# Residual additions of a two-layer diffusion backbone: odd tiles moved from VectorE to GpSimd

**Profile.** How to read it: one execution, slowest core, us unless ns; L and a number is a source line. 1 busy time by engine, 2 the same in 40 slices (tenths; PEclk the granted TensorE clock), 3 DMA queues, 4 the chain that set the end, 5 groups by cost and what they waited for, 6 DMA issues and landing times.

```text
span 3229.1 us, 50926 instructions
## 1 busy us (share of the span) xinstructions
PE 2962.0 (92%) x21012; PEld 2805.4 (87%) x21012; DVE 955.7 (30%) x1578; ACT 572.8 (18%) x970; POOL 1360.4 (42%) x1556
## 2 busy tenths in 40 slices
PE   6999999799888899999979999997988887999996
PEld 3999999698888799999969999997988886999996
DVE  3110111625455531111141101116246465210112
ACT  2000001312213420000130000013132135100011
POOL 1445445343322345544524454453333223555553
PEclk8999999899899899999989999998998998999998
DMA  6332332211012111233213323322111021112211
GB/s 264 130 126 89 131 130 85 92 68 45 32 40 92 53 53 66 78 128 130 98 66 130 118 97 130 126 81 88 55 45 45 27 105 40 65 62 88 78 58 59
DMA packets 46369, 281.85 MB, mean 87 GB/s; under 512 B 5088, under 2 KB 10720, under 8 KB 20512
## 3 DMA queue, kind: packets, MB, share of 16 engines
q1 hardware_dynamic: 39024, 259.43, 22.2%
q10 hardware_dynamic: 7216, 20.60, 1.7%
HBM read 270.04 MB, written 9.97 MB: 87 GB/s over the span
## 4 chain that ended last, share of the span: by engine, by line
PE 85%; DVE 7%; ACT 3%; issue 2%; DMA 1%; DVEq 0%; POOL 0%; ACTq 0%; SPq 0%
PE ps L527 26%; PE ps L529 25%; PE ps L528 25%; ACT rstd L970 2%; PE ps L753 1%; DVE rstd L1399 1%; PE ps L716 1%; PE ps L696 1%; PE ps L559 1%; ACT arena L970 1%; PE ps L736 1%; DVE arena L1387 1%; DMA first_raw<-in_w_mod 1%; DVE arena L1363 1%; PE ps L548 1%
## 5 line engine op out<-in xcount | busy, mean ns | idle before, releaser
L477 POOL TENSOR_SCALAR wsplit<-raw 128x512 fp32r<-128x512 f32 (+2 forms) x776 | 445.4, 601 | 1828.8 <-issue 788.7
L527 PE MATMUL ps<-h,wsplit 128*128 128x320 f32 (+1 forms) x3488 | 1105.9, 317 | 76.2 <-DVE rstd L1399 32.4
L528 PE MATMUL ps<-h,wsplit 128*128 128x320 f32 (+1 forms) x3488 | 1086.5, 312 | 0.0
L529 PE MATMUL ps<-h,wsplit 128*128 128x320 f32 (+1 forms) x3488 | 1086.3, 311 | 0.0
L482 POOL TENSOR_TENSOR wsplit<-raw,wsplit 128x512 fp32r<-128x512 f32 (+2 forms) x776 | 921.4, 1218 | 0.0
L527 PEld LDWEIGHTS ps<-h,wsplit 128*128 128x128 f32 (+1 forms) x3488 | 662.6, 190 | 115.8 <-DVE rstd L1399 57.5
L528 PEld LDWEIGHTS ps<-h,wsplit 128*128 128x128 f32 (+1 forms) x3488 | 662.9, 190 | 0.0
L529 PEld LDWEIGHTS ps<-h,wsplit 128*128 128x128 f32 (+1 forms) x3488 | 662.0, 190 | 0.0
L527 PE MATMUL ps<-hidden,wsplit 128*128 128x320 f32 x1408 | 435.8, 310 | 3.6 <-issue 3.6
L529 PE MATMUL ps<-hidden,wsplit 128*128 128x320 f32 x1408 | 435.1, 309 | 0.0
L528 PE MATMUL ps<-hidden,wsplit 128*128 128x320 f32 x1408 | 435.0, 309 | 0.0
(11 more groups left out here) (172 smaller groups left out, 2415.8 us busy)
## 6 DMA issues: line engine op xcount, KB each, us to landing
raw<-in_w SPq DMA_DIRECT2D x88, 1024.0 KB, 6.3
raw<-in_w_mod SPq DMA_DIRECT2D x60, 1024.0 KB, 4.9
raw<-in_w SPq DMA_DIRECT2D x64, 704.0 KB, 4.0
raw<-in_w_in SPq DMA_DIRECT2D x30, 1024.0 KB, 4.8
first_raw<-in_w_mod SPq DMA_DIRECT2D x12, 1024.0 KB, 4.9
raw<-in_w_out SPq DMA_DIRECT2D x8, 768.0 KB, 4.3
spill<-xT ACTq DMA_DIRECT2D x2, 2560.0 KB, 7.6
xT<-spill ACTq DMA_DIRECT2D x2, 2560.0 KB, 9.4
```

The costliest lines, as they stand in the source:

```text
L477: nc.gpsimd.tensor_scalar(w[:, 0, at], src[:, at], 1.0, 1.0, ALU.mult, ALU.mult)\
L527: mm(out, w[0], x[0], start=first, stop=False)
L528: mm(out, w[0], x[1], start=False, stop=False)
L529: return mm(out, w[1], x[0], start=False, stop=last)
```

**Starting point.**

| | us |
|---|---|
| median of 3 runs | 3232.61 |
| lowest and highest run | 3231.38, 3233.64 |
| span of the profiled execution | 3229.1 |
| TensorE busy in it | 2962.0 (92%) |
| GpSimd busy in it | 1360.4 (42%) |
| VectorE busy in it | 955.7 (30%) |
| ScalarE busy in it | 572.8 (18%) |

**Task.**

```python
def half_ffn(x, j, s):
    h = modulate(rmsnorm(x, g[2 * s]), mod[:, 3 * s], mod[:, 3 * s + 1])
    y = swiglu(h, p['ffn_w1'][l, j], p['ffn_w3'][l, j], p['ffn_w2'][l, j])
    return x + 0.5 * mod[:, 3 * s + 2][:, None] * rmsnorm(y, g[2 * s + 1])
```

**Modification.** GpSimd gets a function `residual(s, sig)` that adds the odd tiles (1, 3, 5, 7) of a block's result to the residual, each after VectorE's multiplication of that tile; VectorE keeps the even ones. GpSimd's adds count on a semaphore of their own, `x_pool`, and ScalarE waits for that one before an odd tile and for `x_ready` before an even one. GpSimd calls `residual` at a fixed place in its sequence of splits: after the split of the first unit of the token mixing's projection (block 0), after the first two units of the second feed-forward block (block 1), after the first two units of layer 1 (block 2 of layer 0), and at the end of the program (block 2 of layer 1).

```diff
+                    def residual(s, sig):
+
+                        for k in range(1, KT, 2):
+                            pool.wait_ge(sig.y_norm, KT * s + k + 1)
+                            nc.gpsimd.tensor_tensor(xT[:, k, :], xT[:, k, :], yT[:, k, :], ALU.add)\
+                                .then_inc(sig.x_pool, 1)
+
                     for s in (0, 2):
                         for grp in range(2):
...
                             for u in range(2):
                                 split(n + u * step, SLOT_W)
+                            if s and grp == 0:
+                                residual(1, sig)
+                            elif l and grp == 0:
+                                residual(2, signals[l - 1])
                             with pool.Fori(0, (GF_T - 3) // 2) as i:
...
                             split(U_GATES, KT * 96)
                             for q in range(15):
                                 split(U_C + q, SLOT_W)
+                                if q == 0:
+                                    residual(0, sig)
...
                             split(U_O2, SLOT_W)
+                    if l + 1 == DEPTH:
+                        residual(2, sig)
...
                             if v % 2 == 0:
-                                if v:
-                                    act.wait_ge(sig.x_ready, KT * (v // 2 - 1) + k + 1)
-                                elif l:
-                                    act.wait_ge(signals[l - 1].x_ready, 2 * KT + k + 1)
+                                if v or l:
+                                    of, r = (sig, v // 2 - 1) if v else (signals[l - 1], 2)
+                                    if k % 2:
+                                        act.wait_ge(of.x_pool, KT // 2 * r + k // 2 + 1)
+                                    else:
+                                        act.wait_ge(of.x_ready, KT // 2 * r + k // 2 + 1)
                                 last = fn(yT[:, k, :], xT[:, k, :], ACT.Square)
...
-                            if k:
+                            if k % 2:
                                 dve.wait_ge(sig.y_norm, KT * s + k)
                                 V.tensor_tensor(xT[:, k - 1, :], xT[:, k - 1, :], yT[:, k - 1, :], ALU.add)\
                                     .then_inc(sig.x_ready, 1)
```

More of the change, by code:

```diff
@@ L165, in __init__ @@
         self.x_ready = new(f"x_ready{l}")
+        self.x_pool = new(f"x_pool{l}")
         self.asp_done = new(f"asp_done{l}")
```

**After the run.** New time over old: 1.008, so slower.

The changed kernel takes 3256.71 us (median of 4 runs, 3256.20 to 3257.79) against 3231.99 us (4 runs, 3226.97 to 3233.64): ratio 1.008, 95% interval 1.0068 to 1.0092. It is slower by about 25 us.

What follows compares the result with a forecast made beforehand. The prediction took the serial chain between blocks, where TensorE waits, as the bound. From 3232.6 us it added 2.5 us for five ordinary handovers and 10 us for the layer boundary: about 3245 us, range 3233 to 3256 us.

Steps and rivals of the forecast that it cites:

- both mechanisms: VectorE and GpSimd disturbing each other at ordinary handovers, plus 2.5 us; GpSimd's adds behind a late split at the layer boundary, plus 10 us.
- half a microsecond for each ordinary handover: At each of five ordinary handovers, a loss of 0.5 us was put between free running and full exclusion.
- 1.9 us gained if the engines ran freely: At a handover, four adds of 2.9 us leave VectorE, but GpSimd's last add ends about 0.9 us later.
- 3.9 us lost if they excluded each other: At a handover, twelve instructions of 0.74 us and four of 1.7 us make 15.7 us instead of 11.8 us.
- the term of 2.5 us: Loss at the five ordinary handovers together, 0.5 us each.
- The 1.7 us: Estimated time of one GpSimd add of 640 columns, from 5.42 us for its subtraction of four of 512 columns.
- The layer boundary: Between the layers, GpSimd's adds wait behind the second weight unit's split: 12 us later, 2.5 us given back, net plus 10 us.
- the term for the sums: At the layer boundary, last square and sum near 1670.5 us, after four adds ending near 1668 us.

**Why the prediction was wrong.**

The prediction was 3245 us (3233 to 3256); measured were 3256.71 us. The direction and the places were right, and both mechanisms were named, but the first was taken at a small part of its size. It forecast 12.5 us of loss, and 24.7 us came.

**The main cause.** The additions by GpSimd did not run beside VectorE but in turns with it, and at one of six places they stood behind a late weight load. The first cost 10.85 us at five handovers by the traces: a group of two multiplications and an addition took 3.54 us where VectorE alone had done the two tiles in 2.94 us. With the norm that the multiplications read put into PSUM, so that only one of their inputs lay in SBUF, the group took 2.20 us and the kernel 3241.97 us. The second cost 12.0 us net: with the adds of that one place back on VectorE the kernel took 3243.30 us, and with them on GpSimd but ahead of the late split 3247.85 us. The kernel before, in 15 runs beside these, took 3228.72 us.

**The step that failed: half a microsecond for each ordinary handover.** The prediction worked out two ends, 1.9 us gained if the engines ran freely and 3.9 us lost if they excluded each other, and went between them, at 0.5 us lost. The measured difference is 1.95 to 2.48 us lost, so the term of 2.5 us should have been 10.85 us. Turns were the truth, with smaller sizes than in the forecast's worse end: twelve instructions of 0.74 us and four GpSimd additions of 1.53 us make 15.0 us (the forecast had 15.7 us, with 1.7 us for an addition), and the trace shows 14.8 us; VectorE alone needed 12.3 us and not 11.8 us, because its first two multiplications met the end of a split. The row that told this was quoted and then discounted: four VectorE instructions took 4.43 us beside GpSimd's subtractions and 1.94 us without. It was the very case, two inputs in SBUF on each side. The 1.7 us came from the same collision: it was scaled from 5.42 us for those four subtractions, which took 4.92 us in the changed kernel with no products beside them; scaled from that, an addition of 640 columns is estimated at 1.54 us. Rows that seem to say the opposite, such as a VectorE instruction of 0.68 us at 1009.55 us beside the same subtractions, unchanged against 0.69 us without them, had one input in PSUM. The Trainium skill, page "SBUF — State Buffer", section "Who interferes with whom", says that a VectorE instruction with two SBUF inputs contends with a GpSimd instruction that reads SBUF, and that one with at most one SBUF input, outside the two-port modes, does not. The traces agree on both halves: 2.89 us for two multiplications in the one case, 1.54 us in the other. Even with the norm in PSUM the five handovers were only 0.35 to 1.56 us shorter than before, not 1.9 us: the additions still took turns, and at the first handover the sums of TensorE set the end.

**The layer boundary: the mechanism right, the size 2 us too small.** The chain (modulation matmuls, load, split, additions, squares, sums) came as described. In the time of the trace before, split and load were forecast to end near 1661 us and ended at 1660.5 us (1665.62 less the 5.11 us by which this trace is late there). The additions took 6.03 us and not 6.8 us. But ScalarE was forecast to have the sums about 2.5 us behind the last addition, and it got them 7.1 us behind it (1671.65 to 1678.77 us), 6.35 us behind the last square. TensorE could not start on tiles 1 to 7 until tile 1 was there, so all seven were still to do: 28 matmuls in 10.75 us. So the sums came 15 us later than before and not 12 us; 3.0 us were given back, not 2.5 us. Net 12 us in place of 10 us. It is luck that the gap is no wider: the term for the sums was 4.6 us short, and the additions and the split, both put too long, hid 1.5 us of that (the last addition ended at 1666.5 us in the time of the trace before, not near 1668 us).

**Not forecast: about 3 us elsewhere.** 1.22 us lie ahead of the first handover, where nothing was changed; among the runs the first multiplication there started anywhere from 593.02 to 596.58 us. Of the 1.7 us in the last stretch, 1.16 us are four summing matmuls that took 2.47 us and not 1.31 us. The windows of just these, with the granted clock as the number after the five engines, first before, then after:

```profile
3206.00:3207.40 1.40, 1.31 (x4) 0.68 (x4) 0.00 (x0) 1.38 (x2) 0.00 (x0) 1.00 0.00 0
```

```profile
3228.40:3230.90 2.50, 2.47 (x4) 1.16 (x4) 0.00 (x0) 1.39 (x2) 0.00 (x0) 0.50 0.00 0
```

One stood at the full level of 2.4 GHz, the other at 1.2 GHz, with the same 3.55 us of idle time before both. All four kernels in which GpSimd adds show the stretch from the last block's first input to its end longer by 1.5 to 1.7 us; the kernel before with only the norm in PSUM does not (476.2 us against 476.5 us); in all four the same summing matmuls took 2.47 us, and in that one 1.32 us. Why the clock was at its lower level there was not tested.

**What to carry to other kernels.**

Before work goes to GpSimd to relieve VectorE, look at where the inputs lie: where both engines ran instructions with two SBUF inputs here, their times added, and GpSimd's was about twice as long (1.53 us against 0.74 us in a row for 128x640 fp32). Put one of VectorE's operands into PSUM (14.7 us gained here), or leave the work where it is. And read the helper engine's program order: work on the critical path that stands behind the wait of a prefetch (a load issued early for later use) inherits that wait, and belongs ahead of it (8.9 us gained here). Neither remedy alone brought the kernel back to its time before (3241.97 and 3247.85 us against 3228.72 us), and both together were not run.

**What the runs showed of the hardware.**

- An instruction's length in the trace contains its wait for the other engine. GpSimd's addition shows 2.05 us where it starts 0.15 us behind a VectorE addition of 0.81 us, and 1.51 us alone; the difference of 0.54 us is most of what is left of VectorE's instruction. VectorE's two multiplications grow by 1.34 us, about the rest of GpSimd's. So VectorE was as busy as before with 24 instructions fewer: 955.2 us against 955.7 us.
- With the norm in PSUM, the first handover was bound by TensorE's sums at reduced clock: from 599.70 to 611.10 us the granted clock was 0.79 of full, and the 32 matmuls took 11.22 us. It was 0.81, with 11.15 us, in the same sums before the change.
- At the boundary of the changed kernel the clock was lower still. In the window of the sums there the granted clock was 0.72 of full, a mixture of the two levels, against 0.88 in the same sums before, and a matmul of the sums took 0.38 us (10.75 us for 28) against 0.31 us (10.02 us for 32):

```profile
1667.90:1678.80 10.90, 10.75 (x28) 6.91 (x28) 0.00 (x0) 5.43 (x9) 3.75 (x3) 0.72 0.00 0
```

```profile
1648.60:1658.70 10.10, 10.04 (x36) 6.67 (x32) 0.00 (x0) 1.54 (x3) 2.41 (x5) 0.88 0.55 208
```

The first is after the change, behind 14.69 us of idle TensorE; the second is before.
